# Turning the gated h by DMA transposes instead of TensorE and ScalarE

**Profiler page.** The page is one execution under the profiler, slowest core; times in us unless marked ns, Lnnn a source line. Parts: engine busy times, 40 slices in busy tenths (PEclk is TensorE's granted clock), DMA queues, the critical chain, the costliest instruction groups (busy, mean ns, idle before and its releaser), DMA issues.

```text
span 1055.4 us, 16792 instructions; the slowest of 8 cores (1052.7 to 1055.4 us)
## 1 busy us (share of the span) xinstructions
PE 973.6 (92%) x5626; PEld 519.9 (49%) x5626; DVE 596.6 (57%) x837; ACT 370.4 (35%) x631; POOL 50.4 (5%) x62
## 2 busy tenths in 40 slices
PE   1566699999999699999999999999999999999997
PEld 1333477857587354444445444444444444444443
DVE  4444523568867654344456634847575656666477
ACT  4354414774566642222225533020212111121343
POOL 4000011000000010000000100000000000000000
PEclk9887899999999999999999999999999999999999
DMA  9934132142041398110244090050505040410033
GB/s 241 235 102 141 41 55 47 22 77 26 1 73 16 42 190 157 14 20 1 41 78 143 2 153 7 1 80 2 80 1 79 2 69 12 50 31 1 1 160 160
DMA packets 47121, 69.95 MB, mean 66 GB/s; under 512 B 3008, under 2 KB 31808, under 8 KB 47040
## 3 DMA queue, kind: packets, MB, share of 16 engines
q0 software_dynamic: 36704, 32.18, 22.5%
q1 hardware_dynamic: 10336, 36.71, 10.7%
HBM read 92.67 MB, written 8.39 MB: 96 GB/s over the span
## 4 chain that ended last, share of the span: by engine, by line
PE 86%; issue 4%; DMA 3%; DVE 3%; ACT 3%; DVEq 0%; POOL 0%; ACTq 0%; POOLq 0%
PE psf L397 63%; PE psf L441 9%; PE psf L445 6%; DMA arena<-w_in 3%; PE psf L452 3%; PE psf L475 1%; ACT arena L719 1%; PE psf L523 1%; PE psf L517 1%; PE psf L555 1%; ACT arena L710 1%; DVE arena L944 1%; PE psf L537 1%; PE psf L587 1%; DVE arena L924 1%
## 5 line engine op out<-in xcount | busy, mean ns | idle before, releaser
L397 PE MATMUL psf<-arena 128*128 128x512 bf16 x3072 | 665.5, 379 | 0.1
L397 PEld LDWEIGHTS psf<-arena 128*128 128x128 bf16 x3072 | 299.9, 98 | 359.2 <-issue 0.3
L825 ACT ACTIVATE arena<-psf 128x512 f32<-128x512 f32 x128 | 76.4, 597 | 309.7 <-PE psf L397 309.7
L1003 DVE SCALAR_TENSOR_TENSOR arena<-psf,arena 128x512 f32<-128x512 f32 x224 | 166.8, 750 | 30.6 <-PE psf L397 11.8
L441 PE MATMUL psf<-arena 128*128 128x512 bf16 (+1 forms) x480 | 126.1, 407 | 44.8 <-DVE arena L891 41.8
L991 DVE SCALAR_TENSOR_TENSOR arena<-psf,arena 128x512 bf16<-128x512 f32 x128 | 88.5, 691 | 138.0 <-ACT arena L825 138.0
L961 DVE TENSOR_TENSOR arena<-psf,arena 128x512 f32<-128x512 f32 x64 | 44.2, 691 | 96.9 <-PE psf L397 96.9
L441 PEld LDWEIGHTS psf<-arena 128*128 128x128 bf16 x480 | 47.4, 104 | 95.7 <-issue 60.4
L799 ACT ACTIVATE arena<-psf 128x512 f32<-128x512 f32 x64 | 38.1, 597 | 123.5 <-PE psf L397 123.5
L776 ACT ACTIVATE arena<-arena 128x512 bf16<-128x512 f32 (+1 forms) x98 | 60.2, 620 | 60.3 <-DVE arena L924 33.0
L712 ACT ACTIVATE arena<-psf 128x512 bf16<-128x512 f32 (+1 forms) x65 | 37.5, 579 | 89.8 <-PE psf L441 68.0
(11 more groups left out here) (70 smaller groups left out, 525.0 us busy)
## 6 DMA issues: line engine op xcount, KB each, us to landing
arena<-xh SPq DMA_DIRECT2D x48, 512.0 KB, 8.6
arena<-w_m POOLq DMA_DIRECT2D x16, 1024.0 KB, 16.1
arena<-w_in POOLq DMA_DIRECT2D x20, 512.0 KB, 8.7
y<-arena SPq DMA_DIRECT2D x16, 512.0 KB, 2.6
arena<-w_out POOLq DMA_DIRECT2D x1, 2048.0 KB, 23.9
arena<-btab SPq DMA_DIRECT2D x3, 512.0 KB, 3.6
arena<-w_po POOLq DMA_DIRECT2D x4, 384.0 KB, 7.6
arena<-gmix_b SPq DMA_DIRECT2D x1, 512.0 KB, 8.4
```

Source lines behind the costliest of these rows:

```text
L397: inst = pe.matmul(o, lhsT=l, rhs=r, start=i == 0, stop=i == len(pairs) - 1)
L825: act.activation(out=rtmp[no % 2], in_=w512(ps), func=AF.Relu).then_inc(relu_done, 1)
L1003: dve.scalar_tensor_tensor(out=hbuf[s][:, hs], in0=w512(full(dve, key)), scalar=r2[:, s:s + 1], in1=hbuf[s][:, hs], op0=ALU.mult, op1=ALU. ...
```

**Starting point.**

| | before |
|---|---|
| time, median of 3 (us) | 1058.84 (1058.28 to 1059.0) |
| the profiled execution's own time (us) | 1057.46 |
| its span, slowest core (us) | 1055.4 |
| spans of all cores (us) | 1052.7 to 1055.4 |
| TensorE busy | 973.6 us (92%) |
| VectorE busy | 596.6 us (57%) |
| ScalarE busy | 370.4 us (35%) |
| GpSimd busy | 50.4 us (5%) |
| DMA, mean over the span | 66 GB/s |

**Reference program.**

```python
h = h + jnp.einsum('bsd,de->bse', merged, w_out[l])
m = _rmsnorm(h, norm_mlp_g[l])
hid = jnp.square(jax.nn.relu(jnp.einsum('bsd,df->bsf', m, w_mlp_in[l])))
h = h + jnp.einsum('bsf,fd->bsd', hid, w_mlp_out[l])
return _rmsnorm(h, norm_final_g)
```

**Modification.** The transposes on TensorE and the copies on ScalarE are taken out, with their sixteen turns at the PSUM banks. SP's queue issues one transposing DMA for each tile, from `hb[s % 3]` (128 tokens x 1024 features, bf16, 256 KB) to its place in `mT`, behind the loads of h. Four semaphores `mt_in` count the arrivals; TensorE waits on them before each T, and VectorE waits for the transpose of tile s - 3 before it writes the buffer again.

```diff
@@ plan_banks
-        if s >= 2:
-            B.take(("mtr", s - 2), ALLB, "act")
-    B.take(("mtr", 14), ALLB, "act")
-    B.take(("mtr", 15), ALLB, "act")
@@ build
+        mt_in = [sem("mt_in%d" % i) for i in range(4)]
@@ pe_program
-                if s >= 2:
-                    turned(("mtr", s - 2), hb, s - 2, hb_done)
-            turned(("mtr", 14), hb, 14, hb_done)
-            turned(("mtr", 15), hb, 15, hb_done)
...
-                                emptied(pe, [("mtr", 4 * T + q) for q in range(4)])
+                                for q in range(4):
+                                    pe.wait_ge(mt_in[q], 16 * (T + 1))
@@ act_program
-            def turned_out(s):
-                key = ("mtr", s)
-                act.activation(out=mT[:, 0:8, s * 128:(s + 1) * 128],
-                               in_=full(act, key)[:, :].bitcast(BF16)[:, 0:1024].rearrange("p (c t) -> p c t", c=8),
-                               func=AF.Copy).then_inc(ps_done[at[key][0]], 1)
-
             for s in range(16):
-                if s >= 2:
-                    turned_out(s - 2)
                 emptied(act, [("wo", s, 0), ("wo", s, 1)])
...
-            turned_out(14)
-            turned_out(15)
@@ dve_program
                 if s >= 3:
-                    full(dve, ("mtr", s - 3))
+                    dve.wait_ge(mt_in[(s - 3) % 4], 16 * ((s - 3) // 4 + 1))
                 dve.tensor_tensor(out=hb[s % 3], in0=hbuf[s], in1=gmlp_b, op=ALU.mult).then_inc(hb_done, 1)
@@ sp_program, after the loads of h
             for s in range(16):
+                sp.wait_ge(hb_done, s + 1)
+                sp.dma_start(out=mT[:, :, s * 128:(s + 1) * 128], in_=hb[s % 3], transpose=True).then_inc(mt_in[s % 4], 16)
+            for s in range(16):
                 sp.wait_ge(scaled, s + 1)
                 sp.dma_start(out=y[s * 128:(s + 1) * 128, :], in_=hbuf[s]).then_inc(y_out, 16)
```

**Effect.** The kernel now needs 0.55% less time.

The changed kernel takes 1052.68 us (median of four, 1051.39 to 1054.23) beside 1058.56 us for the one before on the same chip: ratio 0.9945, 95% interval 0.9928 to 0.9962, so 5.9 us faster.

A forecast was written before the change was run, and what follows sets the result against it. TensorE was taken to bound the kernel where the change acts: 5.85 us of transposes plus 3.14 us of drain, 9.0 us together, off 1058.8 us gives 1049.8 us. Predicted 1050 us, 8 times in 10 between 1048 and 1090 us.

The forecast's parts named there:

- TensorE's transposes cost time in their full length: Output product and after: thirteen times 0.45 us between tiles (5.85 us) plus the 3.14 us drain leave, 9.0 us together.
- ScalarE's copies were off the path: Output stage: ScalarE loses sixteen copies of about 1.02 us, none of them on the chain of waits.
- A transposing DMA must take under about 3.3 us: Between 568 and 618 us, fifteen more tiles allow about 3.3 us each; plain loads suggested 2.6 us or less.
- A transposing DMA of 5 us or more as the way to a slower kernel: Tile 15 lands near 648 us at 5 us per tile, kernel about 1080 us; at 8 us near 1128 us.
- The first transposes end only near 568 us: SP queue, behind nine loads of h: VectorE stalls before its fourth multiply; eight PSUM banks should spare TensorE any cost.
- The weight loads share the DMA engines with only the last two or three transposes: From about 597 us, the next stages' weight loads of 1024 KB each overlap only those transposes; no cost was given.

**Why the prediction was right, and where it was off.**

The forecast was 1050 us; 1052.68 us was measured, and the same kernel took 1050.56 us when it was run again.

**TensorE's transposes cost time in their full length: right.** The forecast took 9.0 us off the path: 5.85 us of transposes between the output products, and 3.14 us behind the last one, where TensorE waited for VectorE before it could turn tile 15. This is the main cause of the gain. With nothing turning h, the stretch from the first addition of the output stage to the last hidden tile fell from 450.1 us to 441.0 us on every core. With only the first fourteen tiles turned by DMA it fell by 6.0 us, with only the last two by 2.8 us.

**ScalarE's copies were off the path: right.** Its busy time fell by 14.5 us; the gain is accounted for by TensorE's part.

**A transposing DMA must take under about 3.3 us: right, but the price was low.** This was the open term. From plain loads the prediction had 2.6 us or less for it; with no bulk load beside them the transposes landed 3.0 to 3.1 us after issue. They also need not follow one another: on core 0 ten of them were issued from 570.9 to 594.2 us, one every 2.6 us, and each landed 3.0 to 3.1 us after its issue, so they overlapped. So the time of one alone does not say how fast they can follow one another.

**A transposing DMA of 5 us or more as the way to a slower kernel: did not come, and its price had a slip.** The text has fifteen more tiles behind 568 us, the sum took sixteen. By its own terms, tile 15 would land near 643 us at 5 us each and the kernel take about 1075 us, not 1080; at 8 us about 1120 us, not 1128.

**The first transposes end only near 568 us, which costs nothing: right in the time, and nearly in the cost.** On core 0 the first one was issued at 547.7 us and landed 19.1 us later. VectorE waited 8.4 to 11.1 us before its fourth multiply, and TensorE, working ahead into the eight PSUM banks, hardly noticed: on the cores where VectorE waited up to 10.9 us TensorE came to the point where it needs the last transpose 74.1 us after the first addition, and on core 0, with 11.1 us, after 74.4 us. But VectorE was still catching up at the end, so the last transpose was issued 55.7 us after the first addition on some cores and up to 56.3 us after it on core 0, which made the late wait there longer. With the weight loads held back, early waits of 8.8 to 10.5 us stood beside a stretch of 441.0 or 441.1 us: they cost nothing. The place behind the loads of h in SP's queue was not the reason for the early wait: with the transposes issued from ScalarE's queue VectorE still waited 7.3 to 10.6 us. What the transposes still shared with the loads were the sixteen DMA engines; that this makes them late is the likely reason, but no run moved the loads.

**The weight loads share the DMA engines with only the last two or three transposes: this step failed.** It was said without a price, and the sum took none. The last transpose, issued as the weight loads of the next two parts began, took up to 20.2 us in place of 3.1, about the 20.7 us between the start of the hidden products and the first use of its tile. On five of eight cores it landed 19.2 to 20.2 us after its issue, and TensorE waited 1.0 to 2.5 us for it. With the weight loads held back until all transposes had landed, no core waited, the stretch was 441.0 to 441.1 us everywhere, and the kernel took 1047.5 us where the changed kernel beside it took 1050.56 us. So this one collision costs 2 to 3 us: 3.1 us by that kernel, 2.1 us by the one in which nothing turns h (1048.5 us), which has the same stretch. On a core it can cost more than the wait alone: in the run again, waits of 2.5 and 2.7 us were followed by a granted clock below 1.00 that cost another 1.7 us. As the slowest core counts, a wait on some cores is paid in full.

The 5.9 us measured at first are 9.1 us less what this takes and less a difference ahead of the change, as far as one profiled execution of each kernel shows. In it the slowest core entered the output stage at 546.1 us, and the latest one of the kernel before at 543.7 us, though the program up to there is the same. Across the traces of all these kernels the latest core enters between 543.0 and 546.8 us. What scatters there was not looked into. The same scatter makes the 1050.56 us look closer to the forecast than the steps were: the kernel before took 1057.8 us beside it, and 9.0 us off that would have been 1048.8 us.

**What to carry to other kernels.**

Here transposes on TensorE cost their full length, 0.45 us for eight, in a stage that TensorE bounds, and a drain besides, as the last tile had to be turned before the next product could start; a DMA transpose takes both away if the consumer can wait. Then look for what else uses the DMA engines at that moment, bulk loads issued by another queue included: a small transfer that is needed soon has to be ahead of them, and one wait on the bulk load's side did that at no cost. Compare the spans of all cores, as the slowest one pays for a wait that others do not have.

**What the runs showed of the hardware.**

- A transposing DMA from SBUF to SBUF of 128 x 1024 bf16 (256 KB) lands 3.0 to 3.1 us after its issue when no bulk load runs beside it, and with one issued every 2.6 us, before the last has landed, each still takes 3.0 to 3.1 us. The profile counts 1056 packets for it, about 250 bytes each.
- Beside weight loads that fill the sixteen engines, the same DMA took 17.0 to 20.6 us when the changed kernel was run again. On core 3 its 1056 packets passed while 2358 packets of the other queue, about 1.2 KB each, moved 2.91 MB. The Trainium skill, "DMA: Bandwidth & Descriptors", under "Queues, rings and completion order", says that each DMA engine goes round the queues it has work for and drains a whole packet from one, typically 9 to 17 descriptors, before it switches. No run here shows such turns: by the profile's counts the two queues did not take equal ones, and none changed the size of a packet. Why the transpose gets so small a share is open.
- The issuing instruction itself holds its queue for up to 13.8 us while the loads of h run (1.2 us otherwise). On an engine that also computes it delays the work behind it: issued from ScalarE's queue, one held it for 12.06 us, and ScalarE's next square came 12.38 us late.
- When the changed kernel was run again, three cores had a wait of 2.4 to 2.7 us on TensorE; on two of them it was followed by slices of 5 us with a granted clock of 0.66 to 0.84; the third kept 1.00. With the transposes issued from ScalarE's queue, a wait of 2.3 us was followed by slices of 0.90 and 0.76.
